# Token tiles normed ahead of the power tables, and the first block's operators behind the first rotations

## The diff under test

The small preparation no longer holds the powers; they are a function of their own, run on VectorE between the statistics of tiles 0 to 3 and those of tile 4. ScalarE norms tiles 0 to 2 first, then tile 3, makes four table copies, and one copy ahead of each later step. TensorE's modulation rows no longer wait for `ident`, `identb` and `pswb`; the bias additions stand ahead of the last tile's scale. `prep_b` and `p_ops(0)` move behind the ropes of block 0, and TensorE's `w_t(0)` and `k_op(0)` into block 1, ahead of its rotations. On the sync queue `pswap` goes ahead of the tiles and `b_re`, `b_im` behind them.

```diff
@@ TensorE, first_stage
+            if b == 1:
+                w_t(0)
+                k_op(0)
             rot(2 * b)
             qk(kind, h, 2)
             rot(2 * b + 1)
             if b in (3, 7):
                 ug_t(b // 4)
-            w_t(b)
-            k_op(b)
+            if b:
+                w_t(b)
+                k_op(b)
@@ TensorE, main
-    q.wait_ge("identb")
-    q.wait_ge("ident")
-    q.wait_ge("pswb")
     for n in range(4):
         mod_row(0, n, n)
+    q.wait_ge("ident")
     for n in range(4):
         mod_col(0, n, 6 + n % 2)
+    q.wait_ge("identb")
     ln(0)
+    q.wait_ge("pswb")
     first_stage()
@@ ScalarE
-    def ln_in():
-        for tt in range(13):
+    def ln_in(steps):
+        for tt in steps:
+            if tt >= 5:
+                power_copy(tt - 1)
...
+    def power_copy(i):
         f, w = slice(0, 64), slice(64, 128)
-        for ri in range(2):
+        if i < 4:
             q.wait_ge("powP")
-            copy(K.E[0][ri][f], K.PP[f, :, ri, :].rearrange("q k g -> q g k"))
-            copy(K.E[0][ri][w], K.PP[w, ::-1, ri, :].rearrange("q k g -> q g k"), "tab", 0)
...
+            half, ri = (f, w)[i % 2], i // 2
+            copy(K.E[0][ri][half], K.PP[half, ::(1, -1)[i % 2], ri, :].rearrange("q k g -> q g k"), *(("tab", 0) if i == 3 else ()))
+            return
+        q.wait_ge("powN")
+        ri, j = divmod(i - 4, 4)
...
+        copy(K.E[1][ri][half, :, ks], K.PN[half, src, ri, :].rearrange("q k g -> q g k"), *(("tab", 1) if i == 11 else ()))
@@ ScalarE, first_stage
-            if b:
+            if b >= 2:
                 k_ev(b - 1)
...
+            if b == 1:
+                bd_ev(0)
+                w_ev(0)
+                k_ev(0)
             rotv(kind, h, 0)
             qk2(kind, h)
             rotv(kind, h, 1)
             q.mark("fm", b)
-            bd_ev(b)
+            if b:
+                bd_ev(b)
             if b in (3, 7):
                 ug_ev(b // 4)
-            w_ev(b)
+            if b:
+                w_ev(b)
@@ ScalarE, main
     prep_tables()
-    prep_powers()
-    ln_in()
+    ln_in(range(0, 4))
+    ln_in(range(4, 5))
+    for i in range(4):
+        power_copy(i)
+    ln_in(range(5, 13))
@@ VectorE, prep_small cut in two, and first_stage
+
+    def prep_powers():
+        S = K.sm
         q.wait_ge("c0")
         q.wait_ge("s0")
...
             if b:
                 k_add(b - 1)
+            else:
+                prep_b()
+                p_ops(0)
             q_ops(b)
@@ VectorE, main
-    ln_in()
     q.wait_ge("psw")
     e.tensor_copy(out=K.pswb[:], in_=K.pswf).then_inc(*q.up("pswb"))
+    ln_in(range(0, 4))
+    prep_powers()
+    ln_in(range(4, 12))
+    for n in range(4):
+        mod_v(0, n)
+    ln_in(range(12, 13))
+    for n in range(4):
+        mod_c(0, n)
...
-    prep_b()
-    p_ops(0)
-    for n in range(4):
-        mod_v(0, n)
-    for n in range(4):
-        mod_c(0, n)
     ln_out(0)
     first_stage()
@@ sync queue
+    e.dma_start(out=K.pswf, in_=dr["pswap"]).then_inc(*dma.up("psw", "psw"))
     for tt in range(4):
         e.dma_start(out=K.xin[tt], in_=dr["xin"][tt * 128:(tt + 1) * 128, :]).then_inc(*dma.up(f"xin{tt}", "xin", tt))
-    for nm, t in (("BR", K.B[0]), ("BI", K.B[1])):
-        e.dma_start(out=t, in_=dr[{"BR": "b_re", "BI": "b_im"}[nm]]).then_inc(*dma.up(nm, nm))
...
-    for nm, t in (("CR", K.Cc[0]), ("CI", K.Cc[1])):
-        e.dma_start(out=t, in_=dr[{"CR": "c_re", "CI": "c_im"}[nm]]).then_inc(*dma.up(nm, nm))
+    for nm, t in (("BR", K.B[0]), ("BI", K.B[1]), ("CR", K.Cc[0]), ("CI", K.Cc[1])):
+        e.dma_start(out=t, in_=dr[{"BR": "b_re", "BI": "b_im", "CR": "c_re", "CI": "c_im"}[nm]]).then_inc(*dma.up(nm, nm))
```

More of the change, by code:

```diff
@@ L955, in prep_tables @@
         e.activation(out=S["s"], in_=S["ldi"], func=AF.Sin, scale=1.0 / 32).then_inc(*q.up("s0"))
-    def prep_powers():
+    def power_copy(i):
         f, w = slice(0, 64), slice(64, 128)
-        for ri in range(2):
+        if i < 4:
             q.wait_ge("powP")
-            copy(K.E[0][ri][f], K.PP[f, :, ri, :].rearrange("q k g -> q g k"))
-            copy(K.E[0][ri][w], K.PP[w, ::-1, ri, :].rearrange("q k g -> q g k"), "tab", 0)
[L963 to L968, removed]
+            half, ri = (f, w)[i % 2], i // 2
[3 more added lines that the diff above has]
+        ri, j = divmod(i - 4, 4)
+        half, ks, src = ((f, slice(0, 8), slice(7, None, -1)), (f, slice(8, 16), slice(15, 7, -1)),
+                         (w, slice(0, 8), slice(8, 16)), (w, slice(8, 16), slice(0, 8)))[j]
+        copy(K.E[1][ri][half, :, ks], K.PN[half, src, ri, :].rearrange("q k g -> q g k"), *(("tab", 1) if i == 11 else ()))
     def xf(blk):
@@ L2049, in sp_program @@
         e.dma_start(out=K.xin[tt % 4], in_=dr["xin"][tt * 128:(tt + 1) * 128, :]).then_inc(*dma.up(f"xin{tt % 4}", "xin", tt))
-    for nm, t in (("psw", K.pswf), ("h0", K.h0), ("keep", K.keep), ("subg", K.subg), ("bglu", K.bglu), ("bfno", K.bfno), ("nz", K.nz), ("Dtab", K.Dtab)):
-        src = dr[{"psw": "pswap", "Dtab": "ssm_d"}.get(nm, nm)]
-        e.dma_start(out=t if nm == "psw" else t[:], in_=src).then_inc(*dma.up(nm, nm))
-    for nm, t in (("CR", K.Cc[0]), ("CI", K.Cc[1])):
-        e.dma_start(out=t, in_=dr[{"CR": "c_re", "CI": "c_im"}[nm]]).then_inc(*dma.up(nm, nm))
+    for nm, t in (("h0", K.h0), ("keep", K.keep), ("subg", K.subg), ("bglu", K.bglu), ("bfno", K.bfno), ("nz", K.nz), ("Dtab", K.Dtab)):
+        src = dr[{"Dtab": "ssm_d"}.get(nm, nm)]
+        e.dma_start(out=t[:], in_=src).then_inc(*dma.up(nm, nm))
+    for nm, t in (("BR", K.B[0]), ("BI", K.B[1]), ("CR", K.Cc[0]), ("CI", K.Cc[1])):
+        e.dma_start(out=t, in_=dr[{"BR": "b_re", "BI": "b_im", "CR": "c_re", "CI": "c_im"}[nm]]).then_inc(*dma.up(nm, nm))
     bmod(0, 4)
```

## The program it belongs to

```python
def _modulate_input(x, cond, w_mod_l, b_mod_l):
    m = jax.nn.silu(cond.astype(F32)) @ w_mod_l.astype(F32) + b_mod_l.astype(F32)
    shift, scale, gate = jnp.split(m[:, None, :], 3, axis=-1)
    h = (_ln(x) * (1.0 + scale) + shift).astype(x.dtype)
    return h, gate
...
    proj = h @ pe['w_in']
    u_a, z_a, q, k, v, z_b = jnp.split(
        proj, [W_A, 2 * W_A, 2 * W_A + W_B, 2 * W_A + 2 * W_B, 2 * W_A + 3 * W_B], axis=-1)
...
    # in _s5_bidir, for each direction d
        mag = jnp.exp(lr * dt)
        ar = mag * jnp.cos(li * dt)
        ai = mag * jnp.sin(li * dt)
        den = lr * lr + li * li
        fr = ((ar - 1.0) * lr + ai * li) / den
        fi = (ai * lr - (ar - 1.0) * li) / den
        bbr = fr[..., None] * br - fi[..., None] * bi
        bbi = fr[..., None] * bi + fi[..., None] * br
...
        _, _, hr, hi = lax.associative_scan(_ssm_combine, (arb, aib, xr, xi), reverse=(d == 1), axis=1)
```

## Baseline

| what | before |
|---|---|
| time, median of 3 runs (range) | 1666.68 us (1665.48 to 1668.85) |
| profiled execution, its own time | 1670.71 us |
| its span on the slowest core | 1669.0 us |
| spans of the 8 cores | 1649.5 to 1669.0 us |
| TensorE busy (share of the span) | 1326.5 us (79%) |
| VectorE busy | 1108.7 us (66%) |
| ScalarE busy | 799.3 us (48%) |
| first matmul starts | 79.2 us |
| first projection of the 16 blocks starts | 114.0 us |

### Profiler output for the unedited kernel

The page is one execution under the profiler, slowest core; times in us unless marked ns, Lnnn a source line. Parts: engine busy times, 40 slices in busy tenths (PEclk is TensorE's granted clock), DMA queues, the critical chain, the costliest instruction groups (busy, mean ns, idle before and its releaser), DMA issues.

```text
span 1669.0 us, 25751 instructions; the slowest of 8 cores (1649.5 to 1669.0 us)
## 1 busy us (share of the span) xinstructions
PE 1326.5 (79%) x8576; PEld 720.0 (43%) x8576; DVE 1108.7 (66%) x1877; ACT 799.3 (48%) x1429; POOL 87.0 (5%) x122
## 2 busy tenths in 40 slices
PE   0179999699699966866777777599499999999994
PEld 0055545343354455344555544344245544444441
DVE  5569886899258754778888888578512225555587
ACT  4524434323333376388888888546633332222211
POOL 0000000000120003000111110000000000000000
PEclk9979999787788998989999999799699999999997
DMA  7762536363998368670333332133800353242153
GB/s 168 186 102 70 120 108 125 133 184 123 213 263 192 109 183 224 146 130 22 67 68 68 68 66 55 54 106 136 172 1 1 90 138 85 94 125 76 63 164 114
DMA packets 91361, 192.36 MB, mean 115 GB/s; under 512 B 23376, under 2 KB 51928, under 8 KB 83552
## 3 DMA queue, kind: packets, MB, share of 16 engines
q1 hardware_dynamic: 68608, 138.92, 26.0%
q0 software_dynamic: 22624, 51.79, 19.5%
HBM read 180.22 MB, written 59.10 MB: 143 GB/s over the span
## 4 chain that ended last, share of the span: by engine, by line
PE 47%; DVE 22%; ACT 11%; issue 10%; DMA 5%; SPq 4%; DVEq 1%; POOL 0%; ACTq 0%; POOLq 0%
PE m_ps L546 5%; PE m_ps L704 5%; ACT m_X L1051 5%; PE m_ps L781 5%; PE m_ps L534 4%; PE m_ps L408 4%; DVE m_X L1368 4%; PE m_ps L794 3%; PE m_ps L801 3%; PE m_ps L593 2%; ACT m_Y L841 2%; SPq L1922 2%; DVE m_nmx L1511 2%; PE m_ps L741 2%; DVE m_stats L1227 2%
## 5 line engine op out<-in xcount | busy, mean ns | idle before, releaser
L841 ACT ACTIVATE m_Y<-m_ps 128x512 bf16<-128x512 f32 (+6 forms) x395 | 226.2, 603 | 202.3 <-PE m_ps L704 78.4
L1511 DVE TENSOR_REDUCE m_nmx<-m_ps 128x1 f32<-128x1280 f32 x128 | 189.9, 1485 | 20.0 <-PE m_ps L593 19.0
L1051 ACT ACTIVATE m_X<-m_ps,m_nmx 128x1280 bf16<-128x1280 f32 x128 | 169.9, 1327 | 26.4 <-DVE m_nmx L1511 21.4
L1368 DVE TENSOR_TENSOR m_X<-m_Y 128x1024 f32<-128x1024 f32 x128 | 151.0, 1221 | 17.3 <-DMA s_opQ<-m_X 10.7
L841 ACT ACTIVATE m_X<-m_ps 128x512 f32<-128x512 f32 (+6 forms) x178 | 78.9, 456 | 157.2 <-PE m_ps L534 52.5
L593 PE MATMUL m_ps<-m_X 128*128 128x512 bf16 (+1 forms) x384 | 92.7, 350 | 64.3 <-ACT m_X L1051 61.9
L408 PE MATMUL m_ps<-m_H,m_wr 128*128 128x512 bf16 x384 | 101.7, 421 | 1.6 <-ACT m_H L865 1.6
L534 PE MATMUL m_ps<-m_wr,m_H 128*128 128x512 bf16 x384 | 100.1, 421 | 0.0
L610 PE MATMUL m_ps<-m_identb,m_X 128*128 128x128 bf16 x704 | 97.3, 223 | 2.8 <-ACT m_X L841 1.3
L704 PE MATMUL m_ps<-m_H,m_wr 128*128 128x512 bf16 x384 | 88.5, 392 | 8.0 <-ACT m_H L865 6.3
L546 PE MATMUL m_ps<-m_H,m_wr 128*128 128x512 bf16 x384 | 89.1, 398 | 0.0
(11 more groups left out here) (247 smaller groups left out, 2563.7 us busy)
## 6 DMA issues: line engine op xcount, KB each, us to landing
m_X<-wfp SPq DMA_DIRECT2D x16, 1024.0 KB, 4.9
m_X<-xin SPq DMA_DIRECT2D x24, 512.0 KB, 4.6
m_wr<-wmod POOLq DMA_DIRECT2D x12, 1024.0 KB, 14.7
m_wr<-win_e POOLq DMA_DIRECT2D x12, 1024.0 KB, 15.6
s_opW<-m_Y SPq DMA_DIRECT2D x16, 512.0 KB, 3.2
s_opQ<-m_X SPq DMA_DIRECT2D x32, 256.0 KB, 4.1
m_Y<-s_opW SPq DMA_DIRECT2D x16, 512.0 KB, 8.4
m_wr<-win_o POOLq DMA_DIRECT2D x8, 1024.0 KB, 10.5
```

The lines of the kernel that those rows point to most:

```text
L841: e.activation(out=out, in_=in_, func=AF.Copy, scale=scale).then_inc(*q.up(*label))
L1051: e.activation(out=K.Pm[i % 2][m], in_=K.bank(3 * m, 3)[:, 0:1280], func=AF.Exp, bias=K.nmx[:, c:c + 1], scale=1.0, accum_out=K.Z[:, h % 2 ...
L1368: e.tensor_tensor(out=t.rearrange("q (g k m) -> q g k m", k=16, m=16), in0=tab[:, gs, :].unsqueeze(3).to_broadcast([128, 4, 16, 16]), in1= ...
L1511: e.reduce_max(out=K.nmx[:, c:c + 1], in_=K.bank(3 * m, 3)[:, 0:1280], axis=AX.X, negate=True).then_inc(*q.up("nm", i, m))
```

## Expected

The prediction took the serial start (powers, copies, normalising, modulation, transposes) to set when the first projection can start. 20 us won less 12.5 us of waits and 2 us for the clock gave 5.5 us: 1661 us, range 1650 to 1673 us.

## On the chip

Slower: a run takes 0.89% more time than it did.

The changed kernel takes 1682.64 us (median of 4 runs, 1682.43 to 1682.97) against 1667.76 us for the kernel before on the same chips: ratio 1.0089, 95% interval 1.0076 to 1.0102. It is slower by about 15 us. Some executions run at a lower clock on one half of the chip and are some per cent longer; medians and ratios leave them out. The spans of its eight cores are 1668.0 to 1681.1 us, those before 1649.5 to 1669.0 us; the profile after is read on core 5, the one before on core 2.

A forecast was written before the change was run, and what follows sets the result against it.

The forecast's parts named there:

- The start, 20 us won: Before the first projection: modulation matmuls leave the path, so transposes start near 83.5 us instead of 103.3 us, 20 us won.
- ScalarE's 29 us of work behind the powers: Start, after powers end near 45.5 us: 16.1 us of copies and nine normalisations of 1.45 us, nothing beside them.
- Given back in the blocks, 12.5 us of waits and 2 us for the clock: Blocks 1 and 2: rotation 2 and second kernel product wait, 12.5 us lost; lower granted clock, 2 us more.
- The way to the other side: Start: weight loads released earlier take DMA engines from tiles 7 to 11, 12 us later; 1673 us; slower by over 0.2%: 0.18.

## Looking back

### Why the prediction was wrong

The prediction said 1661 us, 5.5 us faster, as 20 us won at the start less 14.5 us given back in the blocks of projections and operators; measured were 1682.64 us, 15 us slower. Nothing was won at the start (1.0 us lost), 16.3 us were given back in the blocks, and later stages returned 2.4 us.

**Main cause.** The kernel is slower because four weight loads of 1 MB each start 27 to 46 us earlier than before (37.7 to 62.0 us instead of 83.3 to 89.1 us) and so share the DMA engines with the last five token tiles. That takes the whole gain at the start, and what the moved operators cost in the blocks is left. With these four loads alone held until the last tile has landed, and all else of the change in place, the kernel took 1658.9 us, 23.7 us less and 6.9 us less than the kernel before in the same session (1665.82 us). The loads are set free by the change itself: the modulation matmuls no longer wait for the permutation table (`pswap`), which was loaded behind the tiles on the sync queue; they run when their weights land, and free their slots.

**The start, 20 us won: this is the step that failed.** It was said that the last tile's statistics would stand near 76 us and the transposes start near 83.5 us, from ScalarE's 29 us of work behind the powers. That put the wait for the tiles' loads at nothing. But they weren't there in time: tiles 7 to 11 landed 12.3 to 22.5 us after their issue, the last statistics started at 99.75 us on the slowest core, the transposes at 109.4 us. As the mean of eight cores the first projection starts at 115.7 us, 1.0 us later than before. With the four loads held back the same rows stand at 74.8 us and 84.5 us, and the first projection starts 20.4 us earlier than before, so the 20 us were right for tiles that come in time. Some luck is in that: there the powers ended at 49.4 us, not at 45.5 us, as the three tiles ahead of them were normed by 26.5 us and not by 21 us. ScalarE then needed 31.5 us to the end of the last normalisation (80.9 us), where 34.5 us had been allowed with handovers, and the two misses nearly cancel.

**Given back in the blocks, 12.5 us of waits and 2 us for the clock: the sum held.** It was said that the b product and block 0's first operators, put between the ropes (the rotations of q and k), hold every later step of VectorE, and that TensorE can't catch up. The stage grew by 16.3 us. Taken by itself the operators' move lengthens it by 14.3 us on the kernel before, by 15.1 us with the tiles late and by 14.9 us with the four loads held. How that splits between waits and clock was not measured: TensorE waited 2.06, 6.33 and 2.58 us at three places of block 1 and its granted clock fell to 0.71 and 0.77 in the windows of 140 to 180 us, where it had been at 1.00. The move alone, on the kernel before, took 1668.95 us against 1665.82 us: it starts the blocks 10.5 us earlier and loses 14.3 us in them. In all three pairs it costs a little more than it wins (3.8, 2.1 and 1.5 us at the end of the stage, each from one profiled execution of either kernel); it is not the cause of the loss.

**The way to the other side.** The prediction named this one, the released loads taking the DMA engines from tiles 7 to 11, with 12 us for it and 1673 us as its time. It was about 21 us: the first projection starts at 115.7 us instead of 94.3 us. The error was to keep it as an exception, with 0.18 for a slower kernel, and to give it 12 us. The trace before had what was needed: the DMA engines are fully busy from 20 to 60 us (share 1.00 and 0.99) with 5.5 MB of weights and ropes, the first tile asked for in that stretch (at 49.74 us) kept VectorE waiting 5.70 us, and the change adds 4 MB of weights to a stretch in which 2.5 MB of tiles must still come. In the 25 us from 20 to 45 us these loads moved 4.07 MB with the engines at 98.7%, so four more of 1 MB are, as an estimate, 25 us of all engines. Below are the two windows (share of the DMA engines and GB/s last) and the row of that tile:

```profile
20.00:40.00 20.00, 0.00 (x0) 0.00 (x0) 17.47 (x55) 9.74 (x6) 3.32 (x7) 1.00 1.00 174
40.00:60.00 20.00, 0.00 (x0) 0.00 (x0) 7.69 (x24) 12.29 (x17) 0.00 (x0) 1.00 0.99 204
```

```profile
57.80 1.29 DVE L1227 BATCH_NORM_STATS2 m_stats<-m_X 128x6 f32<-128x512 f32 x2 [5.70 <-DMA m_X<-xin]
```

**Where the time went, in bytes.** Between 20 and 110 us the software queue (q0: weights, ropes) and the hardware queue (q1: tiles and the rest of the sync queue) move the same in the changed kernel and in the one with the loads held; the view gives packets, MB and the time of the packets as a share of 16 engines. First the changed kernel, then the other:

```profile
q0 software_dynamic: 1584, 9.96, 66.6%
q1 hardware_dynamic: 2757, 6.55, 22.3%
```

```profile
q0 software_dynamic: 1584, 9.96, 65.7%
q1 hardware_dynamic: 2751, 6.54, 23.4%
```

The traffic of this stretch is the same to 0.01 MB. Only its order differs, and the order is worth the 23.7 us.

**What the contention does.** In the changed kernel tiles 8 to 11 come 7.8 us apart (76.31 to 99.75 us, three steps), 67 GB/s for 512 KB, while the core's DMA moves 214 GB/s in the window of 80 to 100 us. So the tiles get about a third of what is moved. From 62 to 80 us, when loads of both queues are on their way, the view reads:

```profile
q0 software_dynamic: 562, 2.51, 82.1%
q1 hardware_dynamic: 296, 1.08, 20.1%
```

The tiles' queue has a fifth of the engines' time and 1.08 of 3.60 MB, 30%. The Trainium skill, in "DMA: Bandwidth & Descriptors", section "Queues, rings and completion order", says that each DMA engine goes round the queues that have work and changes only between packets. The trace agrees in that both queues get on in this stretch, but the profile's 562 packets against 296 are not one for one; the turns themselves no run here shows, and why the share is 30% stays open. The Trainium skill, in the same page under "Issuing engines are not separate DMA queues", says that loads issued from different engines run on the same 16 DMA engines and interleave; the trace agrees, with tiles issued by the sync queue slowed from a median of 4.1 us to 18.5 us by loads that GpSimd issued.

### What to carry to other kernels

Work taken off the path also sets its buffers free earlier, and a queue that waits for those buffers starts its loads then. Before counting such a gain, list the loads that the earlier release lets go, and hold them (with a wait on the last urgent load) if urgent ones are still to come in a stretch where the DMA share is already 1.00; here that one wait took 23.7 us off. And work moved from ahead of a stage into it isn't saved if the engine that does it has no slack there: on the kernel before, the operators' move alone won 10.5 us and cost 14.3 us.

### What the runs showed of the hardware

- The two queues use the DMA engines very unevenly. In 20 to 110 us of the changed kernel q0 moved 9.96 MB in 66.6% of the engines' time and q1 6.55 MB in 22.3%: 166 GB/s and 326 GB/s while their packets ran (bytes by share times 90 us). A megabyte of weights costs about twice the engine time of a megabyte of tiles. Contention isn't the reason, as each queue nearly alone shows much the same in the kernel before, 165 GB/s for q0 from 20 to 45 us (first line) and 296 GB/s for q1 from 62 to 76 us (second). Whether it is the queue or the shape of the loads no run here separates.

```profile
q0 software_dynamic: 545, 4.07, 98.7%
```

```profile
q1 hardware_dynamic: 1511, 2.76, 66.6%
```

- An issue on the sync queue can itself be slow. In the changed kernel the issue of `b_re` took 6.58 us and that of `b_im` 4.73 us, while tiles asked for earlier on this queue had not landed (the last, asked for at 79.6 us, landed 20.0 us later); with the four loads held back the same two took 0.43 us each. That the waiting loads slow the issue is likely, but no run shows it:

```profile
83.77 6.58 SPq L2075 DMA_DIRECT2D m_Y<-b_re  x1
...
90.40 4.73 SPq L2075 DMA_DIRECT2D m_Y<-b_im  x1
```
